# A memory projection in fp32, and the same projection from rounded parts and remainders

### What does this kernel compute?

```python
# first block: c (1, 2048), w_ada (2048, 3*2048)
mod = silu(c) @ w_ada + b_ada
shift, scale, gate = split(mod, 3)
h = rms(x, norm_g) * (1 + scale) + shift
proj = h @ w_in
...
# second block: mem (256, 2048), w_mem_kv (2048, 1024)
m_k, m_v = split(rmsnorm(mem, mem_norm_g) @ w_mem_kv, 2)
kc, vc = rmsnorm(m_k, k_norm_c), m_v
oc = softmax(qc @ kc.T * dh**-0.5) @ vc
```

### What does the change do?

The normed memory becomes `mem_hi` (ScalarE, as before but rounded) and `mem_lo` (VectorE, 16 operations of 128x256). Each 128x1024 tile of weights becomes `wm_hi` (ScalarE) and `wm_lo` (GpSimd), each in a ring of three. Four fp32 products in each step become twelve of fp32r. A place of the loaded weights is free once GpSimd has read it, where before TensorE had to be done. The parts lie in the halves of `h`, so all of `h` but its first two pieces waits for the last memory step; before, only pieces 8 to 15 did.

```diff
-        self.memf = pieces(HF, 4096, KT, 256)
+        self.mem_hi, self.mem_lo = (pieces(part, 4096, KT, 256) for part in H)
+        self.wm_hi, self.wm_lo = (pieces(part, 1024, 3, 1024) for part in H)
...
 # TensorE, mem(k)
-        pe.wait_ge(S.memf, k + 1)
-        pe.wait_ge(S.wm[k % MEM_RING], 16 * (k // MEM_RING + 1))
+        pe.wait_ge(S.memr, k + 1)
+        pe.wait_ge(S.wml, k + 1)
         for kv in range(2):
+            whi, wlo = (w[k % 3][:, kv * T:(kv + 1) * T] for w in (M.wm_hi, M.wm_lo))
             for tt in range(2):
-                m = e.matmul(M.banks[MEM_BANKS[2 * kv + tt]], M.memf[k][:, tt * P:(tt + 1) * P],
-                             w[:, kv * T:(kv + 1) * T], start=k == 0, stop=k == KT - 1)
+                hi, lo = (x[k][:, tt * P:(tt + 1) * P] for x in (M.mem_hi, M.mem_lo))
+                bank = M.banks[MEM_BANKS[2 * kv + tt]]
+                e.matmul(bank, hi, whi, start=k == 0, stop=False)
+                e.matmul(bank, lo, whi, start=False, stop=False)
+                m = e.matmul(bank, hi, wlo, start=False, stop=k == KT - 1)
...
 # ScalarE: rounded(0), rounded(1) in setup, then rounded(k + 2) first in mem(k)
+    def rounded(k):
+        if k < KT:
+            act.wait_ge(S.wm[k % MEM_RING], 16 * (k // MEM_RING + 1))
+            act.wait_ge(S.wmd, k - 2)
+            e.activation(M.wm_hi[k % 3], M.wmem[k % MEM_RING], ACT.Copy).then_inc(S.wmh)
...
     def mem_load(k):
-        act.wait_ge(S.wmd, k - MEM_RING + 1)
+        act.wait_ge(S.wml, k - MEM_RING + 1)
...
-        act.wait_ge(S.wmd, KT if k in HIGH else 0)
+        act.wait_ge(S.wmd, KT if k > 1 else 0)
...
 # VectorE
+    def mem_rest(k):
+        dve.wait_ge(S.memf, k + 1)
+        e.scalar_tensor_tensor(out=M.mem_lo[k], in0=M.memt[k], scalar=M.c("mem_g", k, 1),
+                               in1=M.mem_hi[k].bitcast(F32), op0=ALU.mult, op1=ALU.subtract).then_inc(S.memr)
...
     def mem(k):
+        if k == 0:
+            for i in range(4):
+                mem_rest(i)
+        if k < 6:
+            mem_rest(2 * k + 4)
+            mem_rest(2 * k + 5)
...
 # GpSimd
+    def mem(k):
+        pool.wait_ge(S.wmh, k + 1)
+        e.tensor_tensor(M.wm_lo[k % 3], M.wmem[k % MEM_RING], M.wm_hi[k % 3].bitcast(F32), ALU.subtract).then_inc(S.wml)
```

More of the change, by code:

```diff
@@ L425, in __init__ @@
         self.wm, self.wmd, self.memf = many("wm", MEM_RING), sem("wmd"), sem("memf")
+        self.memr, self.wmh, self.wml = sem("memr"), sem("wmh"), sem("wml")
         self.strip = many("strip", 2)
@@ L734, in mem @@
     def mem(k):
-        w = M.wmem[k % MEM_RING]
         same = [ones[:, 0:32]] * 4
@@ L1123, in split @@
             act.wait_ge(S.raw[b], 16 * (j // NRING + 1))
-            act.wait_ge(*((S.item, j - NRING + 1) if j >= NRING else (S.wmd, 11 + 2 * j)))
+            act.wait_ge(*((S.item, j - NRING + 1) if j >= NRING else (S.wml, 11 + 2 * j)))
             e.activation(M.whi[b][:, 0:w], M.wraw[b][:, 0:w], ACT.Copy).then_inc(S.hi)
@@ L1145, in setup @@
         e.activation(M.par[:, 64:80], M.par[:, 64:80], ACT.Exp).then_inc(S.seta)
+        rounded(0)
         gained(2)
         gained(3)
+        rounded(1)
         act.wait_ge(S.setv, 3)
@@ L1155, in gained @@
         act.wait_ge(S.mem[k // 4], 16)
-        e.activation(M.memf[k], M.memt[k], ACT.Copy, scale=M.c("mem_g", k, 1)).then_inc(S.memf)
+        e.activation(M.mem_hi[k], M.memt[k], ACT.Copy, scale=M.c("mem_g", k, 1)).then_inc(S.memf)
+    def rounded(k):
[3 more added lines that the diff above has]
+            e.activation(M.wm_hi[k % 3], M.wmem[k % MEM_RING], ACT.Copy).then_inc(S.wmh)
     def mem_load(k):
-        act.wait_ge(S.wmd, k - MEM_RING + 1)
+        act.wait_ge(S.wml, k - MEM_RING + 1)
         e.dma_start(M.wmem[k % MEM_RING], io["w_mem"][k]).then_inc(S.wm[k % MEM_RING], 16)
     def mem(k):
+        rounded(k + 2)
         if k < 6:
@@ L1591, in rest_of @@
             dve.wait_ge(S.hi, j + 1)
-            dve.wait_ge(S.wmd, 12 + 2 * j if j < NRING else 0)
+            dve.wait_ge(S.wml, 12 + 2 * j if j < NRING else 0)
             e.tensor_tensor(M.wlo[b][:, 0:w], M.wraw[b][:, 0:w], M.whi[b][:, 0:w].bitcast(F32),
                             ALU.subtract).then_inc(S.lo)
+    def mem_rest(k):
+        dve.wait_ge(S.memf, k + 1)
+        e.scalar_tensor_tensor(out=M.mem_lo[k], in0=M.memt[k], scalar=M.c("mem_g", k, 1),
+                               in1=M.mem_hi[k].bitcast(F32), op0=ALU.mult, op1=ALU.subtract).then_inc(S.memr)
     def mem(k):
+        if k == 0:
[4 more added lines that the diff above has]
+            mem_rest(2 * k + 5)
         if k >= 14:
@@ L2239, in gpsimd_program @@
     in_order(beat, dict(
-        setup=nothing, mem=nothing, mem_kv=nothing, mem_norm=idle(3), mem_turn=idle(2), ada=nothing, h=h, begun=begun, hv=nothing,
+        setup=nothing, mem=mem, mem_kv=nothing, mem_norm=idle(3), mem_turn=idle(2), ada=nothing, h=h, begun=begun, hv=nothing,
         gates=idle(GATE_STEPS), hg=idle(11), attend=attend, window=window, put=put, x_load=nothing, h2=h2, index=idle(3), topk=idle(48), mix_load=nothing, out_load=nothing, end=nothing,
@@ L2270, in setup @@
                 if i in (4, 5):
-                    sp.wait_ge(S.memf, 8 * (i - 3))
+                    sp.wait_ge(S.memr, 8 * (i - 3))
                     sp.wait_ge(S.msq, 8 * (i - 3))
```

### Where does the old version spend its time?

The page is one execution under the profiler, slowest core; times in us unless marked ns, Lnnn a source line. Parts: engine busy times, 40 slices in busy tenths (PEclk is TensorE's granted clock), DMA queues, the critical chain, the costliest instruction groups (busy, mean ns, idle before and its releaser), DMA issues.

```text
span 2596.4 us, 33094 instructions
## 1 busy us (share of the span) xinstructions
PE 2580.0 (99%) x13414; PEld 2077.6 (80%) x13414; DVE 1028.8 (40%) x1622; ACT 1082.6 (42%) x1769; POOL 1140.5 (44%) x580
## 2 busy tenths in 40 slices
PE   8999999999999999999999999999999999999999
PEld 3778777877888888888888888888888888888887
DVE  3963444435444421344785343334333223312300
ACT  4334344444445432344444444444444444333311
POOL 0014444343434454543454444445555556554543
PEclk9999999999999999999999999999999999999999
DMA  9953333233333244422222333333333333333443
GB/s 398 389 176 111 106 99 113 82 118 102 122 102 114 86 134 146 126 89 81 90 81 86 106 99 100 103 100 106 102 107 119 120 110 111 119 108 115 148 145 104
DMA packets 97785, 322.84 MB, mean 124 GB/s; under 512 B 10977, under 2 KB 13025, under 8 KB 93025
## 3 DMA queue, kind: packets, MB, share of 16 engines
q1 hardware_dynamic: 92016, 301.16, 34.9%
q10 hardware_dynamic: 5616, 19.56, 2.0%
HBM read 303.90 MB, written 16.78 MB: 124 GB/s over the span
## 4 chain that ended last, share of the span: by engine, by line
PE 97%; DVE 3%; DMA 0%; ACT 0%; issue 0%; POOL 0%; SPq 0%; DVEq 0%; ACTq 0%
PE bank L824 28%; PE bank L826 28%; PE bank L825 28%; PE bank L767 2%; PE bank L1019 1%; PE bank L1008 1%; PE bank L939 1%; DVE TA L1610 1%; PE bank L1002 1%; PE bank L973 1%; DVE first L1610 1%; DVE wlo L1593 0%; PE bank L1055 0%; PE bank L1070 0%; PE bank L788 0%; PE bank L866 0%
## 5 line engine op out<-in xcount | busy, mean ns | idle before, releaser
L2127 POOL TENSOR_TENSOR wlo<-wraw,whi 128x1024 fp32r<-128x1024 f32 (+3 forms) x420 | 970.2, 2310 | 1318.4 <-ACT whi L1125 1318.2
L824 PE MATMUL bank<-Hhi,whi 128*128 128x512 f32 x2720 | 1093.6, 402 | 0.2 <-POOL Hlo L2231 0.2
L826 PE MATMUL bank<-Hhi,wlo 128*128 128x512 f32 x2720 | 1061.9, 390 | 0.0
L825 PE MATMUL bank<-Hlo,whi 128*128 128x512 f32 x2720 | 1060.5, 390 | 0.0
L1125 ACT ACTIVATE whi<-wraw 128x1024 fp32r<-128x1024 f32 (+3 forms) x438 | 440.5, 1006 | 685.9 <-PE bank L826 647.2
L824 PEld LDWEIGHTS bank<-Hhi,whi 128*128 128x128 f32 x2720 | 511.0, 188 | 113.8 <-issue 9.9
L826 PEld LDWEIGHTS bank<-Hhi,wlo 128*128 128x128 f32 x2720 | 510.6, 188 | 109.2
L825 PEld LDWEIGHTS bank<-Hlo,whi 128*128 128x128 f32 x2720 | 511.4, 188 | 103.5 <-issue 2.2
L824 PE MATMUL bank<-Ohi,whi 128*128 128x512 f32 x320 | 127.9, 400 | 0.0
L826 PE MATMUL bank<-Ohi,wlo 128*128 128x512 f32 x320 | 124.8, 390 | 0.0
L825 PE MATMUL bank<-Olo,whi 128*128 128x512 f32 x320 | 124.6, 389 | 0.0
(11 more groups left out here) (272 smaller groups left out, 2733.9 us busy)
## 6 DMA issues: line engine op xcount, KB each, us to landing
wraw<-in_w_in SPq DMA_DIRECT2D x293, 512.0 KB, 3.5
TA<-in_w_ada SPq DMA_DIRECT2D x22, 1024.0 KB, 17.1
first<-in_w_ada SPq DMA_DIRECT2D x32, 512.0 KB, 4.5
wraw<-in_w_out SPq DMA_DIRECT2D x32, 512.0 KB, 3.5
wraw<-in_w_o SPq DMA_DIRECT2D x32, 512.0 KB, 3.5
first<-in_w_ada SPq DMA_DIRECT2D x10, 1024.0 KB, 14.0
wmem<-in_w_mem ACTq DMA_DIRECT2D x16, 512.0 KB, 9.4
wraw<-in_w_beg ACTq DMA_DIRECT2D x16, 512.0 KB, 7.7
```

The costliest lines, as they stand in the source:

```text
L824: e.matmul(out, hi[:, c], xhi[k], start=first and j == 0, stop=False)
L825: e.matmul(out, hi[:, c], xlo[k], start=False, stop=False)
L826: m = e.matmul(out, lo[:, c], xhi[k], start=False, stop=last and end)
L2127: e.tensor_tensor(M.wlo[b][:, 0:w], M.wraw[b][:, 0:w], M.whi[b][:, 0:w].bitcast(F32), ALU.subtract).then_inc(S.lo)
```

### What were the times without the change?

| what | value |
|---|---|
| time, median of 3 | 2596.97 us |
| profiled execution: time, span | 2597.67 us, 2596.4 us |
| granted TensorE clock | 1.00 of full |
| busy: TensorE, VectorE, ScalarE, GpSimd | 99%, 40%, 42%, 44% |
| DMA in each 10 us from 10 to 80 us | 415 to 422 GB/s |
| memory steps on TensorE | 8.11 to 77.40 us |
| first product of the next stage | starts at 78.56 us |
| last `w_ada` reduction, and last remainder of `h` in VectorE's timeline | end at 163.8 and 165.6 us |

### What happened to the run time?

The edit hardly moved the run time (+0.49%).

The changed kernel takes 2609.95 us (median of 4 runs, 2609.73 to 2610.12) where the kernel before, by then with a fourth run, takes 2596.91: a ratio of 1.0049, with a 95% interval of 1.0036 to 1.0061, or 13.0 us more. The profiled execution took 2609.88 us with a span of 2608.6 us, 12.2 us above the span before. The time lies at the upper end of the predicted range, which ended at 2610.

A forecast was written before the change was run, and what follows sets the result against it. VectorE's tenth w_ada reduction was taken to set the end: 33.9 + 45.9 = 79.8 us against 71.3, so 8.5 us, with up to 1 returned by later waits; about 8 us more, 2605 us, range 2596.5 to 2610.

The forecast's parts named there:

- VectorE's tenth reduction sets the end: Memory's stage: VectorE, DMA-bound until its tenth w_ada reduction ends at 71.3 us, has hardly a gap until about 165 us.
- TensorE's gain is worth nothing: Memory's stage: fp32r products take 11 us off TensorE, which would then wait for VectorE, so nothing is gained at the end.
- the two engines take turns: GpSimd and VectorE alternate on such operations: a GpSimd subtraction took 3.46 us, mean 2.31; a VectorE operation 2.20, usually 0.75 or less.
- The sum to the tenth reduction: Memory's stage: nine GpSimd subtractions, 21.6 us, plus ten reductions, 24.3 us, from 33.9 us give 79.8 us at the soonest.
- The 16 small remainders fall mostly in its idle 22 us: VectorE's 16 small remainders were expected mostly within its 22 us of idle time; no separate cost was given.
- The waits that VectorE had later may return up to 1: VectorE's later waits before the change could give back up to 1 us of the 8.5 us delay.
- the predicted 8 us: Whole kernel: about 8 us more expected, 2605 us; slower by over 0.2% had chance 0.66.
- The strongest way to no loss: GpSimd runs in VectorE's DMA waits of 1.3 us and more, or doesn't block reductions: about 2597 us; within 0.2%, chance 0.30.

### Why the prediction had the direction, and where its sum was short

**The main cause of the 13.0 us.** The 16 subtractions that the change gives to GpSimd, and VectorE's operations on two tiles of SBUF, exclude each other, and VectorE sets the end of this stage. Eight of the stage's ten `w_ada` reductions went from 2.4 us to 4.45 us each. With GpSimd's subtractions taken out of the change, the kernel took 2603.85 us instead of 2609.95: 6.1 us. Nearly 7 us stayed, by a second cost that lay hidden behind the first: ScalarE rounds the memory's last weights and waited 6.02 us for their load, with the next stage's first weights in line behind. That made the first remainder of `h` 3.2 us late, and a lower granted clock behind TensorE's longer wait added 2.6. With that rounding also moved back, the kernel took 2596.87 us, the time of the kernel before (2597.20). The two costs are not two parts of the 13.0 us side by side: in the changed kernel VectorE is so late that it never waits for that rounding. No run moved the rounding back with GpSimd's subtractions in place; that it costs nothing there is read from the trace.

**That VectorE's tenth reduction sets the end, and TensorE's gain is worth nothing: right.** The prediction put the end at the point where VectorE's reductions stop waiting for DMA. The tenth ended 9.9 us later, and the first remainder of `h`, on which the next stage's products wait, started 9.5 us later. The gain of 11 us that the prediction worked out for TensorE didn't arrive even there: its memory steps waited for the remainders, the last of them for a load that ScalarE had waited 6.01 us for, and ended at 79.9 us, not 77.4. In the run with both costs removed the steps had as many products, ended near 77.4 us, and the time was that of the kernel before.

**That the two engines take turns: right.** The prediction took it from one GpSimd operation of 3.46 us and one VectorE operation of 2.20 us, later in the kernel. The Trainium skill, "SBUF — State Buffer", section "Who interferes with whom", states the rule: a VectorE instruction with two SBUF inputs and a GpSimd instruction that reads SBUF hold a shared port in turn, each for its whole length. The trace agrees: a reduction beside a subtraction took 4.45 us, 2.4 alone.

**The sum to the tenth reduction: close, by two wrong terms that nearly cancelled, which is luck.** The prediction counted nine turns of 2.4 us behind a first reduction at 33.9 us, with nothing for a late start, and found 79.8 us; measured were 81.2. What happened is a sum of three: the first reduction started 7.4 us later (41.35 against 33.91); eight turns, not nine, added 16.0 us, 2.0 each (39.8 us from the first start to the tenth end, less 23.8 us of work), where the prediction had 21.6; and the 13.5 us that the reductions used to wait for DMA were gone. 7.4 + 16.0 - 13.5 = 9.9.

**"The 16 small remainders fall mostly in its idle 22 us": true of ten, but not harmless.** VectorE makes the small remainders of the memory ahead of its reductions. Ten ended by 31.7 us, inside the idle time of before; the other six ended at 41.4. They take turns with GpSimd as well, 2.7 us for a pair that takes 0.9 without GpSimd, and the last pair waits for ScalarE, so the reductions start 7.4 us late. The prediction had nothing for this. Without GpSimd they started 3.5 us late, which the waits for DMA absorbed.

**"The waits that VectorE had later may return up to 1": wrong in sign, on balance.** The prediction took up to 1 us off the delay, for waits that VectorE had behind the tenth reduction before the change, and let TensorE wait for VectorE at no cost. About 0.4 us did come back, up to the first remainder of `h`. But TensorE waited 8.21 us, the granted clock fell to 0.62 and 0.87 in the two following windows of 10 us, and the first ten products came 0.43 us apart, the lower of the clock's two levels (1.2 GHz and 2.4). The Trainium skill, "TensorE: Matmul & The Clock Gate", section "What's actually happening", states that an idle array falls to the lower of these levels; this trace agrees. The next weights' places came free 2 us late, VectorE waited for them, and its delay grew from 9.5 to 11.6 us. With TensorE kept busy through that wait, the clock stayed at 1.00, the delay stayed at 9.7 us, and the kernel took 2607.74 us, 2.2 less (2606.78 to 2611.58 in five runs; the two kernels' intervals overlap, so the trace carries this more than the time).

So the predicted 8 us were 8.5 at the tenth reduction, less about half a microsecond; measured delays were 9.9 there, 11.6 after the first steps of the next stage, and 12.2 at the end of the profiled execution. The last 0.6 us, behind the stage, are not traced.

**The strongest way to no loss** was that GpSimd would run in VectorE's waits for DMA. It does, as far as they reach: with lighter subtractions alone (1.89 us) in the kernel before, the reductions took 6 us more in all and the time was 2598.36 us, no loss that can be measured. With subtractions of the full length alone it was 2602.23 us, 5.0 more than before; as those slowed VectorE's setup too, and with it TensorE, this isn't shown to be the price of the reductions' turns alone.

### What carries over to other kernels?

Waits for DMA between the operations of the engine that sets the pace are a budget: a late start, turns with another engine, and small extra work draw on the same one, and each looks free until the sum exceeds it. Ahead of giving GpSimd work beside VectorE, add up both engines' time on two-tile operations over the stretch as if one engine did all of it, and compare with the stretch. That sum is on the high side: here ten reductions and eight subtractions of 2.4 us make 43.0 us, and 39.8 were measured. And when an engine in line order takes on a step that ends in a load, look at what stands behind that step: here it was the next stage's first weights.

### What did the runs show of the hardware that was not expected?

- A turn can cost the rest of the other engine's operation even where one's own is tiny: in the changed kernel VectorE's setup operation on 128x16 elements took 2.25 us beside a GpSimd subtraction, and 0.17 us without one.
- Where both engines had work nearly all the time, they alternated one for one: ten reductions in a row of 4.42 to 4.46 us, with GpSimd's subtractions alone added.
- A GpSimd subtraction of 128x1024 took 1.89 us with the same tile as both inputs, and 2.34 to 2.40 us with two tiles, both undisturbed.
